# Delta heads of a hybrid decoder step: norms ahead, gates behind, steps placed anew

## The chip, the cores and the metric

The kernel runs on one core of one Trainium2 chip. The metric is the device time of one execution in microseconds. One execution was also recorded by the hardware profiler; all rows here are from that one.

## What is computed

One layer of a decoder trunk for 512 prompt tokens and 32 sample tokens (8 requests of 4), all float32: a projection, a gated delta rule in 8 heads beside a causal pooling, an output projection, then cross-attention into 256 memory tokens. The change touches the delta rule, cut here to what matters:

```python
qkv, conv_new = short_conv(proj[..., :QKV_W], conv_buf, conv_w)       # 4 taps, then SiLU
q = l2norm(q) * GDN_DK ** -0.5;  k = l2norm(k)                        # per head, 128 wide
beta = sigmoid(...);  g = -exp(a_log) * softplus(... + dt_bias)       # per head and token
gc = cumsum(g)                                                        # per chunk
low = einsum('ik,jk->ij', k * beta, k) * decay_strict
t_inv = triangular_solve(low + eye, eye)
u = t_inv @ (v * beta);  w = t_inv @ (k * beta * exp(gc))
a_intra = (q @ k.T) * decay_incl
# per chunk, in order:
v_new = u - w @ s
o = (q * exp(g)) @ s + a_intra @ v_new
s = s * exp(g_last) + k_dec.T @ v_new
o_a = rmsnorm(o, gdn_norm) * silu(z_a)
```

## The kernel before

TensorE multiplies 128 weight tiles of 2048 x 128, one after the other. Each is read by SP into one of four `raw` buffers (`load_ahead`, L219), rounded to its high half by ACT (`cast_high`, L229), its low half left over by VectorE (`split_low`, L238), and multiplied in three parts over 16 steps k (`multiply`, L250): 6 matmuls of 272 columns for each k. A tile writes banks 2 * (q % 2) and the next of PSUM tensor `pj`, and waits until the tile before last has been read from there (`pj_read`).

The head stage has four tiles for each head h, q = 0 to 3: its q, k, v and z columns. The delta rule of head n = h - 1 is worked out beside the tiles of head h, and that of the last head beside the first four tiles of the pool stage. Its small matmuls are functions made by `pe_delta`, and `PLACE` says behind which tile q and which k each stands in TensorE's order; `steps` hands them to `multiply`. They use PSUM tensor `dk`. On the other engines `act_delta`, `dve_delta` and `pool_delta` write out the order by hand, in a part for each q. Every engine works in the order written; semaphores alone tie them to each other.

For head n: ACT applies Silu to the convolved q, k, v and to z, squares q and k (L865); `norms` (L1094) sums the squares with a matmul of ones; ACT makes the inverse roots (Ln, Exp); VectorE makes the decay differences from `gcb` (L944, L945), multiplies k and q by the roots (L947); `gram` (L1100 to L1106) makes k k', k q' and k turned; VectorE makes `lt`, masks it and sums it to `comp` (L956 to L963). ACT stores `comp` to DRAM and loads it back spread over partitions as `rep` (L887, L889); VectorE solves the 16 x 16 blocks in 30 short steps (`substitute`, L923, L926) and spreads the result into `uu` (`spread`, L1033, L1035). `turn_u` (L1119), then three levels (`level_p` L1131, `level_u` L1143, L1146) with copies on ACT (L895, L898) and differences on VectorE (L983, L985) make the inverse of a chunk. Then comes the recurrence over the four chunks: `state_k` (L1153), `v_new` (L1165), `state_o` (L1176 to L1179), VectorE's `rr`, `vn` and `sst` between them, the sample tokens' steps, and `o_norm` (L1216), ACT's root of it (L910, L912), POOL's product with Silu(z) (L1083), and the gated output into `mixo` (L1027, L1028).

Beside this, `act_take` (L811 to L813) moves the products of q, k and v of head h out of PSUM into the one buffer `ext`. It waits for `ext_state`, which POOL gives (`pool_ext`, L792) once the convolution of the product before (`dve_conv`, L840 to L848) has read `ext`. SP loads the rows `gcb` and `betab` of head n (`sp_delta`, L1244) behind the weight load of q = 0, which waits until the tile before is done. VectorE's wait for both stands ahead of L944. VectorE's q = 3 part, where the change leaves it as it is:

```python
if c == 0:
    dve.tensor_copy(sst[:, 0, :], dk[:, 2, 0:P]).then_inc(s_ready, 1)
    split()
```

## Time and profile before

| | |
|---|---|
| median of 3 runs | 1847.74 us (1846.16 to 1848.2) |
| profiled execution, its own time | 1846.78 us |
| its span | 1844.7 us |
| TensorE matmul busy | 1746.2 us (95%) |
| VectorE, ScalarE, GpSimd busy | 801.7, 583.8, 168.9 us |
| mean granted TensorE clock | 0.981 |
| head stage and the first quarter of the pool stage | about 230 to 960 us of the span |

Busy means that an instruction of the engine runs. The granted clock is a share of full speed: 1.00 is 2.4 GHz, 0.50 is 1.2 GHz. Matmuls overlap, so the start of the next row tells more than a duration does.

### The profile page before, as it was taken

What the parts mean: (1) busy time and instruction counts of PE and PEld (TensorE: products, weight loads), DVE (VectorE), ACT (ScalarE), POOL (GpSimd) and SP (SyncE); (2) the same over time, 40 slices, a digit from 0 to 9 for tenths busy, and PEclk for the clock granted to TensorE, in tenths of its full rate; (3) what the DMA queues carried; (4) which work ended last, traced back from release to release, by engine and by line L of the source; (5) the groups of instructions that cost most, each with busy time, mean ns of one, the idle gap of its engine ahead of it and who ended that gap; (6) DMA issues with size and microseconds to landing.
All of it is one profiled execution on the core that took longest, in us unless ns stands there. A gap on an engine that the chain in (4) does not pass through costs nothing.

```text
span 1844.7 us, 32597 instructions
## 1 busy us (share of the span) xinstructions
PE 1746.2 (95%) x13536; PEld 1667.5 (90%) x13536; DVE 801.7 (43%) x1304; ACT 583.8 (32%) x880; POOL 168.9 (9%) x180
## 2 busy tenths in 40 slices
PE   6999999898998989889899999999999999999997
PEld 5999998898888989889899999999999997579997
DVE  5665445655555565555543344333211134332222
ACT  5554344241414324141432222222212223222222
POOL 0000000121111112111110000111000000001110
PEclk9999999999999999999999999999999999999999
DMA  7996733232413223241423233444443359533332
GB/s 217 272 255 192 204 105 94 62 107 62 117 38 107 82 62 106 60 120 37 118 63 101 75 100 106 141 140 129 127 133 91 114 199 394 178 89 100 106 98 103
DMA packets 323640, 230.75 MB, mean 125 GB/s; under 512 B 11001, under 2 KB 305666, under 8 KB 318098
## 3 DMA queue, kind: packets, MB, share of 16 engines
q1 hardware_dynamic: 321330, 224.19, 41.3%
q10 hardware_dynamic: 2240, 5.57, 1.1%
q8 instruction: 51, 0.84, 0.2%
q14 instruction: 19, 0.16, 0.0%
HBM read 204.47 MB, written 25.63 MB: 125 GB/s over the span
## 4 chain that ended last, share of the span: by engine, by line
PE 82%; DMA 7%; DVE 6%; ACT 3%; issue 2%; POOL 0%; DVEq 0%; SPq 0%; ACTq 0%; POOLq 0%
PE pj L250 63%; DMA rep<-rep_scratch 3%; PE dk L2021 2%; DMA out_dram<-mst 1%; DVE xs L926 1%; DVE xt L923 1%; PE pj L2040 1%; PE dk L1131 1%; PE dk L1146 1%; PE dk L1952 1%; PE dk L323 1%; PE dk L1094 1%; PE pj L1963 1%; PE dk L1571 1%; PE pj L2049 1%
## 5 line engine op out<-in xcount | busy, mean ns | idle before, releaser
L250 PE MATMUL pj<-a_hi,w_high 128*128 128x272 f32 x2560 | 556.2, 299 | 6.0 <-issue 4.2
L250 PE MATMUL pj<-a_hi,w_low 128*128 128x272 f32 x2560 | 534.1, 290 | 0.0
L250 PE MATMUL pj<-a_lo,w_high 128*128 128x272 f32 x2560 | 533.0, 290 | 0.0
L238 DVE TENSOR_TENSOR w_low<-w_raw,w_high 128x2048 fp32r<-128x2048 f32 x128 | 293.1, 2290 | 411.6 <-ACT w_high L229 411.4
L250 PEld LDWEIGHTS pj<-a_hi,w_high 128*128 128x128 f32 x2560 | 407.1, 191 | 16.7 <-issue 14.7
L250 PEld LDWEIGHTS pj<-a_lo,w_high 128*128 128x128 f32 x2560 | 407.6, 191 | 0.0
L250 PEld LDWEIGHTS pj<-a_hi,w_low 128*128 128x128 f32 x2560 | 404.6, 191 | 0.0
L229 ACT ACTIVATE w_high<-w_raw 128x2048 fp32r<-128x2048 f32 x128 | 244.4, 1910 | 38.5 <-PE pj L250 36.9
L250 PE MATMUL pj<-hm_hi,w_high 128*128 128x256 f32 x512 | 151.9, 297 | 0.4 <-DVE w_low L238 0.4
L250 PE MATMUL pj<-hm_hi,w_low 128*128 128x256 f32 x512 | 145.0, 283 | 0.0
L250 PE MATMUL pj<-hm_lo,w_high 128*128 128x256 f32 x512 | 145.0, 283 | 0.0
L250 PE MATMUL pj<-mix_hi,w_high 128*128 128x272 f32 x512 | 105.9, 288 | 0.0
L250 PE MATMUL pj<-mix_lo,w_high 128*128 128x272 f32 x512 | 105.6, 288 | 0.0
L250 PE MATMUL pj<-mix_hi,w_low 128*128 128x272 f32 x512 | 105.2, 287 | 0.0
L250 PEld LDWEIGHTS pj<-hm_hi,w_high 128*128 128x128 f32 x512 | 98.2, 192 | 1.3 <-DVE w_low L238 0.7
L250 PEld LDWEIGHTS pj<-hm_lo,w_high 128*128 128x128 f32 x512 | 98.4, 192 | 0.0
L250 PEld LDWEIGHTS pj<-hm_hi,w_low 128*128 128x128 f32 x512 | 98.1, 192 | 0.0
L250 PEld LDWEIGHTS pj<-mix_hi,w_high 128*128 128x128 f32 x512 | 80.5, 189 | 0.1
L250 PEld LDWEIGHTS pj<-mix_hi,w_low 128*128 128x128 f32 x512 | 80.3, 188 | 0.0
L250 PEld LDWEIGHTS pj<-mix_lo,w_high 128*128 128x128 f32 x512 | 80.1, 188 | 0.0
L1698 POOL TENSOR_TENSOR acc<-acc,sqx 128x544 f32<-128x544 f32 x32 | 47.2, 1475 | 351.1 <-ACT sqx L1655 164.8
L848 DVE SCALAR_TENSOR_TENSOR yq<-ext,hw,yq 128x568 f32<-128x568 f32 x72 | 64.7, 899 | 2.6
(374 smaller groups left out, 1783.5 us busy)
## 6 DMA issues: line engine op xcount, KB each, us to landing
w_raw<-in_w_in_dram SPq DMA_DIRECT2D x48, 1024.0 KB, 5.9
w_raw<-in_w_ck_dram SPq DMA_DIRECT2D x16, 1024.0 KB, 6.2
w_raw<-in_w_cv_dram SPq DMA_DIRECT2D x16, 1024.0 KB, 6.0
w_raw<-in_w_out_dram SPq DMA_DIRECT2D x16, 1024.0 KB, 6.1
w_raw<-in_w_cq_dram SPq DMA_DIRECT2D x16, 1024.0 KB, 5.9
w_raw<-in_w_co_dram SPq DMA_DIRECT2D x16, 1024.0 KB, 6.1
rep<-rep_scratch ACTq DMA_DIRECT2D x8, 640.0 KB
xr<-xT_scratch SPq DMA_DIRECT2D x16, 272.0 KB, 6.3
```

What stands on the lines that cost most here:

```text
L229: act.activation(high[q % 2][:], raw[q][:], ACT.Copy).then_inc(hi_cast, 1)
L238: dve.tensor_tensor(low[q][:], raw[q][:], high[q % 2][:].bitcast(F32), ALU.subtract).then_inc(lo_split, 1)
L250: mm = pe.matmul(pj[:, 2 * (q % 2) + b, 0:n], wt[:, k, :], x(k, o, n), start=(k == 0 and m == 0), stop=(k == KT - 1 and m == 2))
L323: mm = pe.transpose(dk[:, slot % 3, m * rows:(m + 1) * rows], src[0:rows, k * P:(k + 1) * P], ident[0:rows, 0:rows])
L848: a = dve.scalar_tensor_tensor(y, ext[:, j:j + YN], hw[:, j, q:q + 1], y, ALU.mult, ALU.add)
L923: eng.tensor_tensor(xt[:, :, j + 1:BLK], rep[:, j, :, j + 1:BLK], xs[:, :, j:j + 1].to_broadcast([P, CH + 1, BLK - 1 - j]), ALU.mult).then ...
L926: eng.tensor_tensor(xs[:, :, j + 1:BLK], xs[:, :, j + 1:BLK], xt[:, :, j + 1:BLK], ALU.add).then_inc(sub_step, 1)
L1094: mm = pe.matmul(dk[:, i, 0:HALF], ones, SQ[:, i // 2, (i % 2) * HALF:(i % 2 + 1) * HALF], start=True, stop=True)
L1131: mm = pe.matmul(chunk(dk[:, 0], c), ltm[:, c, :], tt_[:, c, :], start=True, stop=True)
L1146: mm = pe.matmul(chunk(dk[:, 2], c), p1[:, c, :], uu[:, c, :], start=True, stop=True)
L1698: pool.tensor_tensor(acc[:], acc[:], sqx[:], ALU.add).then_inc(acc_done, 1)
L2021: mm = pe.matmul(scp(h)[:, i // 2, (i % 2) * 256:(i % 2) * 256 + 256], qx[:, DT * h + d, i * P:(i + 1) * P], ktb[h % 2][:, d, :], start=(d ...
```

## The change

In TensorE's order, `norms` of the next head moves from tile 0 into tile 3 of the head before (behind k = 14), the output norm `o_norm` from the end of tile 3 into tile 0 of the next (k = 1), `gram` from tile 1 into tile 0 (k = 5), turning k becomes a step of its own, and all others get new places. ACT applies Silu to q and k in place in `yq` (`act_qk`, in tile 3 of the head before), takes Silu of z straight from PSUM in place of a copy, issues the store and load of `comp` in its q = 0 part with the cast between them, and takes tile 1 at the end of its q = 1 part instead of within q = 2. VectorE works on the sums and masks in q = 0, ahead of the split, and writes the gated output of the head before (`dve_gated`) there; the convolution of v moves from q = 3 to q = 0 of the next head, and in q = 1 the split goes behind `spread`. POOL's gate goes into q = 0 of the next head (`pool_gate`).

```diff
-            at_least(dve, qk_silu if q < 2 else vz_silu, h)
+            at_least(dve, kq_normed if q < 2 else v_silu, h)
...
+        def act_qk(act, m):
+
+            act.wait_ge(conv_done, 3 * m + 2)
+            act.activation(yq[:, 0:2, 0:SEQ], yq[:, 0:2, 0:SEQ], ACT.Silu)
+            act.activation(conv_sample2(), conv_sample2(), ACT.Silu).then_inc(qk_silu, 1)
+            act.wait_ge(qk_silu, m + 1)
+            at_least(act, vn_done, 4 * m)
+            act.activation(prompt2(SQ), yq[:, 0:2, 0:SEQ], ACT.Square)
+            act.activation(sample2(SQ), conv_sample2(), ACT.Square).then_inc(sq_done, 1)
...
+        def act_o_ln(act, m):
+            act.wait_ge(osum_done, m + 1)
+            act.activation(halves(rno[:]), dk[:, 0:2, 0:HALF], ACT.Ln, scale=1.0 / P, bias=eps_col).then_inc(oln_done, 1)
+
+        def act_o_exp(act, m):
+            act.wait_ge(oln_done, m + 1)
+            act.activation(rno[:], rno[:], ACT.Exp, scale=-0.5).then_inc(rno_ready, 1)
...
             if q == 0:
-                at_least(act, so_done, 4 * n)
-                act.wait_ge(conv_done, 3 * n + 3)
-                for y, o in ((yq[:, 0], kq[:, 1]), (yq[:, 1], kq[:, 0])):
-                    act.activation(o[:, 0:SEQ], y[:, 0:SEQ], ACT.Silu)
-                    a = act.activation(sample3(o), ext_sample(y)[:, :, 0:NT], ACT.Silu)
-                a.then_inc(qk_silu, 1)
...
-                act.preload_act_table_set("natural_log_exp_and_others")
-                cast()
-                rows()
                 act.wait_ge(ssq_done, n + 1)
-                act.activation(rn.rearrange("p (b m) -> p b m", b=4), dk[:, 0:4, 0:HALF], ACT.Ln, bias=eps_col).then_inc(ln_done, 1)
+                act.activation(prompt2(rn), dk[:, 0:2, :], ACT.Ln, bias=eps_col)
+                act.activation(rn[:, 2 * SEQ:2 * TOK], dk[:, 2, 0:2 * NS], ACT.Ln, bias=eps_col).then_inc(ln_done, 1)
...
+                act.activation(rn[:, 2 * SEQ + NS:2 * TOK], rn[:, 2 * SEQ + NS:2 * TOK], ACT.Exp, scale=-0.5).then_inc(rn_done, 1)
+                if not is_zero(n):
+                    act_o_ln(act, n - 1)
                 act.wait_ge(d_ready, n + 1)
                 act.activation(dd[:, 0, 0:SEQ], dd[:, 0, 0:SEQ], ACT.Exp)
                 act.activation(ds_[S_, :], ds_[S_, :], ACT.Exp).then_inc(d_exp, 1)
+                if not is_zero(n):
+                    act_o_exp(act, n - 1)
                 act.activation(gcb[:], gcb[:], ACT.Exp).then_inc(eg_ready, 1)
+                act.preload_act_table(ACT.Silu)
+                act.wait_ge(tile_done, 4 * (8 + n) + 4)
+                at_least(act, rz_ready, n)
+                act.activation(halves(zs[:]), product(3), ACT.Silu).then_inc(pj_read, 1)
+                act.wait_ge(comp_ready, n + 1)
+                act.dma_start(rep_d.rearrange("a (j f) -> (a j) f", j=BLK), comp[:].rearrange("p c i -> p (c i)")).then_inc(rep_stored, 16)
+                cast()
...
+                at_least(act, oa_done, n)
+                act.dma_start(rep[:].rearrange("p j c i -> p (j c i)"),
...
+                act.wait_ge(conv_done, 3 * n + 3)
...
+                act.activation(vs[:, 0:SEQ], yq[:, 2, 0:SEQ], ACT.Silu)
+                act.activation(sample3(vs), ext_sample(yq[:, 2])[:, :, 0:NT], ACT.Silu).then_inc(v_silu, 1)
+                rows()
             if q == 1:
                 cast()
-                act.wait_ge(comp_ready, n + 1)
-                act.dma_start(rep_d.rearrange("a (j f) -> (a j) f", j=BLK), comp[:].rearrange("p c i -> p (c i)")).then_inc(rep_stored, 16)
-                act.wait_ge(rep_stored, 16 * n + 16)
-                act.dma_start(rep[:].rearrange("p j c i -> p (j c i)"),
-                              rep_d.unsqueeze(1).to_broadcast([P // BLK, BLK, BLK * (CH + 1) * BLK])).then_inc(rep_loaded, 16)
                 rows()
+                act.wait_ge(t0_done, n + 1)
+                act.activation(tt_, dk[:, 0, :].rearrange("p (c n) -> p c n", c=CH), ACT.Copy).then_inc(t_ready, 1)
...
             if q == 2:
                 cast()
-                act.wait_ge(t0_done, n + 1)
-                act.activation(tt_, dk[:, 0, :].rearrange("p (c n) -> p c n", c=CH), ACT.Copy).then_inc(t_ready, 1)
                 for l in range(L0, LEVELS):
                     act.wait_ge(p1_done, NLEV * n + l - L0 + 1)
                     act.activation(p1, dk[:, 0, :].rearrange("p (c n) -> p c n", c=CH), ACT.Copy).then_inc(p1_ready, 1)
...
-                    if l == L0:
-                        late_take()
                 rows()
             if q == 3:
+                if not is_last(n):
+                    act_qk(act, n + 1)
                 act.wait_ge(so_done, 4 * n + 4)
...
                 act.activation(sqo[:, SEQ:TOK], os_, ACT.Square).then_inc(o_squared, 1)
-                act.wait_ge(osum_done, n + 1)
...
+                act.preload_act_table_set("natural_log_exp_and_others")
+                if is_last(n):
+                    act_o_ln(act, n)
+                    act_o_exp(act, n)
...
         def dve_delta(dve, n, q, split, conv):
 
             if q == 0:
-                split()
                 conv()
...
                 dve.wait_ge(rn_done, n + 1)
-                dve.tensor_tensor(kq[:, 0:2].rearrange("p r n -> p (r n)"), kq[:, 0:2].rearrange("p r n -> p (r n)"), rn,
+                dve.tensor_tensor(kq[:, 0:2, 0:SEQ], yq[:, 0:2, 0:SEQ], prompt2(rn), ALU.mult)
+                dve.tensor_tensor(kq[:, 0:2, SEQ:TOK].rearrange("p r (b t) -> p r b t", b=NB), conv_sample2(), sample2(rn),
...
-                dve.wait_ge(eg_ready, n + 1)
-                dve.wait_ge(kq_normed, n + 1)
-                dve.tensor_tensor(kq[:, 2], kq[:, 1], gcb[:], ALU.mult).then_inc(qg_ready, 1)
-            if q == 1:
                 kk = dk[:, 0:2, :].rearrange("p b (c n) -> p (b c) n", n=2 * P)
                 dve.wait_ge(kk_done, n + 1)
...
                 dve.tensor_reduce(comp[S_, CH, :], us[S_, :].rearrange("p (a i) -> p i a", i=BLK), AX_X, ALU.add).then_inc(comp_ready, 1)
+                if not is_zero(n):
+                    dve_gated(dve, n - 1)
                 dve.wait_ge(dmi_ready, n + 1)
...
+                split()
+                dve.wait_ge(eg_ready, n + 1)
+                dve.wait_ge(kq_normed, n + 1)
+                dve.tensor_tensor(kq[:, 2], kq[:, 0], gcb[:], ALU.mult).then_inc(qg_ready, 1)
+                dve.wait_ge(kt_done, n + 1)
...
                 dve.tensor_tensor(kd, dk[:, 3, :].rearrange("p (c n) -> p c n", c=CH),
...
                 dve.tensor_scalar(kds[S_, :], dk[S_, 2, P:2 * P], hc[S_, 2, 4:5], None, ALU.mult).then_inc(kd_ready, 1)
                 start_columns(dve)
-                split()
+            if q == 1:
                 dve.wait_ge(rep_loaded, 16 * n + 16)
                 substitute(dve, n)
                 spread(dve, n)
+                split()
...
                     if l == L0:
+                        split()
+                    if l == L0 + 1:
                         conv()
-                    if l == L0 + 1:
-                        split()
...
-                    if c == CONV_C:
-                        conv()
...
-                dve.wait_ge(rz_ready, n + 1)
...
+                if is_last(n):
+                    dve_gated(dve, n)
...
+        def dve_gated(dve, m):
+
+            dve.wait_ge(rz_ready, m + 1)
+            g = gain[:, G_GDN:G_GDN + 1]
...
+        def pool_gate(pool, m):
+
+            pool.wait_ge(rno_ready, m + 1)
+            pool.wait_ge(pj_read, 4 * (8 + m) + 4)
+            pool.tensor_tensor(rno[:], rno[:], zs[:], ALU.mult).then_inc(rz_ready, 1)
...
+                if not is_zero(n):
+                    pool_gate(pool, n - 1)
...
             def gram(pe):
                 pe.wait_ge(kq_normed, n + 1)
+                at_least(pe, oln_done, n)
...
+                pe.transpose(dk[S_, 2, P:2 * P], kq[:, 1, SEQ:TOK], ident).then_inc(kk_done, 1)
+
+            def turn_k(pe):
+                at_least(pe, oa_done, n)
                 for c in range(CH):
-                    mm = pe.transpose(chunk(dk[:, 3], c), chunk(kq[:, 0], c), ident)
-                mm.then_inc(kk_done, 1)
+                    mm = pe.transpose(chunk(dk[:, 3], c), chunk(kq[:, 1], c), ident)
+                mm.then_inc(kt_done, 1)
...
+        def norms(m):
+
+            def step(pe):
+                pe.wait_ge(sq_done, m + 1)
+                pe.wait_ge(cols_ready, 1)
+                at_least(pe, s0_new, m)
+                for i in range(2):
+                    pe.matmul(dk[:, i, :], ones, SQ[:, i * SEQ:(i + 1) * SEQ], start=True, stop=True)
+                pe.matmul(dk[:, 2, 0:2 * NS], ones, SQ[:, 2 * SEQ:2 * TOK], start=True, stop=True).then_inc(ssq_done, 1)
...
+        def o_norm(m):
+
+            def step(pe):
+                pe.wait_ge(o_squared, m + 1)
+                pe.wait_ge(s0_new, m + 1)
+                if not is_last(m):
+                    pe.wait_ge(ln_done, m + 2)
...
         PLACE = [
-            (0, 6), (1, 0), (2, 3), (1, 10),
-            (2, 5), (2, 7), (2, 8), (2, 10), (2, 12), (2, 14),
-            (3, 0), (3, 1), (3, 2), (3, 2), (3, 4), (3, 5), (3, 6), (3, 6), (3, 7),
-            (3, 8), (3, 9), (3, 10), (3, 10), (3, 11), (3, 12), (3, 12), (3, 15),
+            (0, 5), (0, 12), (1, 15), (1, 8),
+            (2, 1), (2, 3), (2, 4), (2, 6), (2, 8), (2, 10),
+            (2, 12), (2, 13), (2, 14), (2, 14), (3, 0), (3, 1), (3, 2), (3, 2), (3, 4),
+            (3, 5), (3, 6), (3, 7), (3, 7), (3, 8), (3, 9), (3, 10),
         ]
+        O_NORM_AT, NORMS_AT = 1, 14
         EXT_AT = {1: 6, 2: 12, 3: 4}
...
                 steps[q].setdefault(k, []).append(f)
+            if not is_zero(n):
+                steps[0].setdefault(O_NORM_AT, []).append(o_norm(n - 1))
+            steps[3].setdefault(NORMS_AT, []).append(o_norm(n) if is_last(n) else norms(n + 1))
...
-                        act_delta(act, h - 1, q, cast, rows, lambda: act_take(act, h, 1))
-                    if is_first(h) or q != 1:
+                        act_delta(act, h - 1, q, cast, rows)
+                    if q < 3:
                         act_take(act, h, q)
...
                             dve_conv(dve, h, q - 1)
+                        else:
+                            dve_conv(dve, h - 1, 2)
```

For the last head nothing follows, so its output norm, gate and gated output stay in its own q = 3 part.

## Rows read from the trace of the kernel before

**Rows 1.** Waits of TensorE, whole program: us in total, times, longest.

```profile
PE dk L1119 <- DVE smp L1035: 49.3, 8, 6.7
...
PE pj L250 <- DVE a_lo L2179: 1.8, 1, 1.8
```

**Rows 2.** Timeline of TensorE, one head: start us, us, line, operation [idle before].

```profile
550.73 1.08 PE L1216 MATMUL dk<-dd,cst 128*128 128x272 f32 x4
...
557.85 2.07 PE L1094 MATMUL dk<-sq,cst 128*128 128x272 f32 x8 [0.80 <-ACT sq L865]
...
567.28 1.89 PE L1100 MATMUL dk<-kq 128*128 128x256 f32 x8
...
590.99 1.12 PE L1119 MATMUL dk<-cst,x 128*128 128x128 f32 x4 [6.00 <-DVE smp L1035]
...
597.76 1.05 PE L1143 MATMUL dk<-x 128*128 128x128 f32 x8
...
611.01 0.38 PE L1165 MATMUL dk<-vbk,x 128*128 128x128 f32 x2
...
631.42 1.08 PE L1216 MATMUL dk<-dd,cst 128*128 128x272 f32 x4
```

**Rows 3.** Stretches: length, busy us of TensorE, granted clock, DMA share, GB/s.

```profile
350.30:356.30 6.00, 6.00 (x37) 0.71 0.01 3
...
591.00:597.00 6.00, 6.00 (x30) 0.57 0.00 0
...
913.40:919.50 6.10, 6.03 (x37) 0.70 0.00 0
...
1630.00:1632.00 2.00, 2.00 (x12) 0.60 0.00 0
```

**Rows 4.** Timeline of SP's queue, start of the first head and this head.

```profile
312.32 0.40 SPq L219 DMA_DIRECT2D w_raw<-in_w_in_dram  x1
...
314.55 0.43 SPq L1244 DMA_DIRECT2D betab<-row_scratch  x1
...
551.30 0.41 SPq L219 DMA_DIRECT2D w_raw<-in_w_in_dram  x1
...
554.11 0.35 SPq L1244 DMA_DIRECT2D betab<-row_scratch  x1
```

**Rows 5.** DMA issues, 551 to 573 us: KB, us from issue to landing.

```profile
betab<-row_scratch SPq DMA_DIRECT2D x1, 272.0 KB, 5.5
```

**Rows 6.** Timeline of VectorE in this head.

```profile
564.65 0.87 DVE L944 TENSOR_SCALAR dd<-gcb,hc 128x128 f32<-128x128 f32 x4
...
565.58 1.27 DVE L947 TENSOR_TENSOR kq<-kq,vbk 128x1088 f32<-128x1088 f32 x1
...
570.09 0.69 DVE L956 TENSOR_TENSOR lt<-dk,dd 128x512 f32<-128x512 f32 x1 [1.50 <-PE dk L1106]
...
583.10 0.24 DVE L923 TENSOR_TENSOR xt<-rep,xs 128x75 f32<-128x75 f32 x1 [5.27 <-DMA rep<-rep_scratch]
...
590.86 0.67 DVE L976 TENSOR_TENSOR vbk<-dk,hc 128x512 f32<-128x512 f32 x1
...
613.11 2.29 DVE L238 TENSOR_TENSOR w_low<-w_raw,w_high 128x2048 fp32r<-128x2048 f32 x1 [0.18 <-ACT w_high L229]
615.39 0.35 DVE L995 SCALAR_TENSOR_TENSOR rr<-dk,hc,vbk 128x128 f32<-128x128 f32 x1
```

**Rows 7.** Timeline of ScalarE in this head.

```profile
573.97 0.33 ACTq L887 DMA_DIRECT2D rep_scratch<-comp  x1
575.52 0.61 ACTq L889 DMA_DIRECT2D rep<-rep_scratch  x1
...
610.53 0.40 ACT L811 ACTIVATE ext<-pj 128x272 f32<-128x272 f32 x1 [2.55 <-PE pj L250]
...
611.15 1.93 ACT L229 ACTIVATE w_high<-w_raw 128x2048 fp32r<-128x2048 f32 x1
```

**Rows 8.** Timeline of GpSimd in this head.

```profile
595.12 0.21 POOL L792 COPY ext<-sct 128x24 f32 x1 [22.38 <-DVE yq L848]
```

## What the change will do to the time

> **What bounds the kernel now.** I read the waits of TensorE first. Over the whole program its one large wait is turn_u (L1119) for VectorE's spread (L1035): 49.3 us in 8 times, once per head [rows 1]. Then the timeline of TensorE over one head [rows 2]. I count from 550.73, where the last product matmul of the tile before has ended, and call it 0; the next head's zero is at 631.42, so a head takes 80.7. In it TensorE stood 6.0 ahead of 590.99 and 0.8 ahead of 557.85, and the rest is work. The clock rows [rows 3] show the second half of the price: behind the gap TensorE goes on at the lower level, 1.2 GHz, and the granted clock averages 0.57 over 591 to 597. In the first 6 us behind the eight gaps the mean is 0.51 to 0.76 (first and last stand); 1 minus the mean, times the 6 us, is what is lost: 2.6 here, 2.1 on average. So a head is 80.7 - 6.0 - 0.8 - 2.6 = 71.3 of plain work and 9.4 of standing and slow clock. The change can win at most 9.4 x 8 = 75 us. It removes no TensorE work: norms become 2 matmuls of 512 and one of 64 columns instead of 4 of 272, the same 1088 columns, 1.8 either way (L1094, less the overlap with the next row) [rows 2].
>
> The wait is the end of a chain that I call by its end, U, the moment the block inverses are spread: row copies, normed k and q, gram, masks and sums (comp), a trip to DRAM (rep), 30 short steps of substitute, spread. Now U is at 590.99 - 550.73 = 40.2.
>
> **The change, step by step.** The design places turn_u earlier: behind slot 15 of tile 1 instead of slot 3 of tile 2 (a slot is the 6 matmuls of one k; from 557.85 to 567.28 stand norms and 10 slots, so a slot is 0.76 and the 16 of a tile 12.1). Does U move as far? I follow the new order with durations of the old rows.
>
> 1. Row copies. VectorE reads gcb for d_ (L944) and waits for both copies. SP issues them behind the weight load that waits for the tile before, and the change leaves that alone. betab is issued 3.4 after zero and lands 5.5 later, at 8.9 [rows 4, 5]. For the first head, with no store of s ahead of it, it was 314.55 - 312.32 = 2.2 behind the weight load, itself 0.6 after zero: 2.2 + 0.6 + 5.5 = 8.3. The new order stores s some 4 us earlier, so I take 8.3 (7.7 to 9.4). Today this costs nothing, as VectorE comes there at 13.9 (564.65) [rows 6]. In the new order VectorE stands there from 0 on.
> 2. Normed k and q. d_ takes 0.93 (564.65 to 565.58), the product 1.27 plus a small one of 0.15, so kq is ready at 10.7. The norms themselves were made before and are not late. TensorE comes to gram (slot 5) at 6 x 0.755 + 0.9 for o_norm (L1216) = 5.4. **First stall: 5.3.**
> 3. gram to comp. From gram's start to lt it is 2.8 with the turning of k, which is now apart: 2.35. Then lt to comp_ready 3.9 (570.09 to 573.97) [rows 6, 7]: 16.9.
> 4. The trip. ACT issues the store, and now casts (1.93, L229 [rows 7]) before it issues the load; today the two issues are 1.55 apart, so this becomes 2.3: 19.2. From the load's issue to the first step of substitute it is 583.10 - 575.52 = 7.6. Beside it runs now the weight load of the next tile, which I give 1 (0 to 3): 27.8. substitute and spread take 7.9 (583.10 to 590.99): **U = 35.7**. That is only 4.5 earlier than today.
> 5. TensorE meanwhile: gram 2.2, ten slots and the turning of k, so tile 0 ends at 21.0; the low half of tile 1 is split only at 19.2 + 2.3 = 21.5, **stall 0.5**. With 12.8 of work it comes to turn_u at 34.3, **stall 1.4**. Then the split of tile 2 stands behind spread on VectorE, 2.29 [rows 6], so tile 2 starts at U + 2.35 = 38.05, **stall 1.95**.
> 6. Level one. In the new order ACT takes tile 1 out of PSUM (act_take) ahead of the cast of q = 2 and the copy p1; late_take is gone. act_take waits for ext_state from POOL, which waits for the conv of head h's q on VectorE, which stands behind split and vb. From U: split 2.35, then vb's start to the end of POOL's copy 4.5 (590.86 to 595.33) [rows 6, 8], the take 0.6 (610.53 to 611.15), the cast 1.9, p1 about as long as the take, 0.6, and 0.1 for the last hand-over: U + 10.1 = 45.8. TensorE comes to level_u(4) at 38.05 + 3.9 = 42.0. **Stall 3.8.**
> 7. From there to the next zero. Today level_u(4) starts at 597.76, 47.0 after zero, of which 47.0 - 9.4 = 37.6 is work. The new order has 4 slots (3.0) and the norms (1.8) less before it, so 32.8, and 71.3 - 32.8 = 38.5 behind it.
> 8. v_new(1). The steps of the recurrence move four slots up, so state_o(0) lies in tile 2, but split() still stands in VectorE's q = 3 part behind the first copy of sst (L1011), and it needs the cast that ACT can only begin when tile 2 is done. v_new(1) needs rr, which is behind that split. Today tile 3 starts one slot before 611.01, at 610.25; take at 610.53, cast at 611.15, split at 613.11, rr at 615.39 plus 0.35 [rows 2, 6, 7]: 5.5 after the tile's start. Today v_new(1) is behind slot 4 and waits for nothing; in the new order it is behind slot 0, at 0.8. **Stall 4.7**, and this one does not depend on any DMA.
>
> Sum: 45.8 + 38.5 + 4.7 = 89.0 against 80.7, so +8.3 a head before the clock. What goes: 9.4. What comes: 5.3 + 0.5 + 1.4 + 1.95 + 3.8 + 4.7 = 17.7.
>
> Clock. Gaps of 5.3 and 4.7 are near the 6.2 (49.3 / 8) that brought it down 8 times in 8, and it came down once for less: waits of 1.8 and less stand ahead of the stretch 1630 to 1632, where the mean is 0.60 [rows 1, 3]. So I take a fall for gram, where it delays the chain, and for v_new(1), and for level_u(4) in half of the heads: 2.5 x 2.1 = 5.25 a head (bounds 0 and 6.3). Seven heads have all of it: 7 x (8.3 + 5.25) = 95. The eighth runs beside the pool stage, without conv and take ahead of p1: 8.3 - 3.8 + 4.2 = 8.7. Together +103.6. The profiled execution took 1846.8 (1844.7 of it span), the median of the runs is 1847.7, 0.9 above it: **1951** on the runs.
>
> What costs nothing: Silu in place and z from PSUM shorten ACT's list, but ACT's length is in none of the steps above; the table loads stay two a head; dve_gated lies behind comp_ready while the trip runs. Between d_ready (9.3) and the read of z stand ACT's exponentials, a table load and POOL's gate, all ops of one pass over 544 columns, and there are 11.7 until tile 1 needs the bank at 21.0; were that not enough, each us over it would be a us of stall.
>
> A rule of the skill on the trip: the Trainium skill, DMA: Bandwidth & Descriptors, section Queues, rings and completion order, says that each DMA engine takes turns between the queues it has work for, a packet at a time. The table goes through ACT's queue and the weights through SP's, and no stretch of this trace has them together. By that rule the overlap could cost more than my 1 us; it is the third rival.
>
> **The rivals.**
> - *The clock stays up.* The same stalls with no fall: 7 x 8.3 + 4.5 = 62.6, so 1910. For it: the gaps are shorter than those seen. Against: the fall ahead of 1630. Chance 0.15.
> - *U comes early enough (faster).* Were the row copies and the trip short enough, all but step 8 would be hidden: period = U + 10.1 + 38.5 + 4.7 + 2.1 = U + 55.4, which beats 80.7 from U = 25.3 down; with U below 23 only v_new(1) is left, 71.3 + 4.7 + 2.1 = 78.1, -2.6 a head, 1827. For it: gram's placement only makes sense so. Against: U would have to lie 10 below what rows of durations give. Chance 0.06.
> - *The trip is stretched by the weight load.* The weight load is issued at 21.5, when 5.3 of the table's 7.6 are left (19.2 to 26.8). If sharing stretches these by three quarters, 4 instead of my 1, the table lands 3 later: 7 or 8 times, +22, 1973. For it: two large transfers at once, where today they are apart. Against: nothing that the rows show. Chance 0.14.
> - *The reorder does next to nothing.* The stalls replace each other one for one, if conv or split were not in the way as I read them: within 4 us of before. Chance 0.02.
>
> **How the numbers follow.** Forecast 0.63, rivals 0.15, 0.06, 0.14, 0.02. The range runs from 1905 (no clock fall, rows at 7.7) to 1978 (all three falls, trip stretched). Faster by over 0.2% 0.06, within 0.2% 0.02, slower by over 0.2% 0.92; 0.2% is about what a measurement of this kernel tells from no change.
>
> **What would show it.** In the profile after: TensorE waits once per head at gram for VectorE's kq (5), at level_u for ACT's p1 (4), at v_new(1) for rr (5), and shortly at turn_u and at the start of tile 2 for w_low; VectorE waits for the row copies until 8; and the granted clock falls up to three times a head, not once. If gram starts at 5 to 6 after zero, step 1 is wrong; if v_new(1) has no wait, step 8 is, and the time would be 45 lower.

## The result, and the profile after

| | before | after |
|---|---|---|
| median of the runs | 1847.97 us (1846.16 to 1849.18, 4 runs) | 1941.31 us (1940.09 to 1944.51, 4 runs) |
| profiled execution | 1846.78 us | 1944.51 us |
| its span, mean granted clock | 1844.7 us, 0.981 | 1942.7 us, 0.966 |

After stands to before as 1.0509 (95%: 1.049 to 1.0527). The change makes the kernel 5% slower; the prediction was 1951 (1905 to 1978).

The waits of TensorE in the kernel after, whole program (us in total, times, longest):

```profile
PE dk L1132 <- DVE kq L971: 43.0, 8, 5.7
PE dk L1200 <- DVE rr L1023: 38.0, 8, 4.8
PE dk L1178 <- ACT x L930: 22.2, 7, 3.2
...
PE pj L250 <- DVE w_low L238: 9.4, 8, 1.5
```

Where one wait of 49.3 stood [rows 1] there are now three large ones and a small one: gram for the normed k and q, v_new(1) for rr, level_u(4) for ACT's copy p1, and the start of tile 2 for its split weights. The wait of turn_u is down to 0.2 in one head, so the change did what it says: TensorE no longer waits for spread. It waits in four other places.

One head on TensorE, after (start us, us, line, operation, idle before it). I count from 592.73 as zero, where the last product matmul of the old tile (L250, started at 592.48) is done; the next zero is at 684.93, so this head takes 92.2 where the one in [rows 2] took 80.7.

```profile
594.23 1.08 PE L1271 MATMUL dk<-sqo,cst 128*128 128x272 f32 x4
...
603.82 3.78 PE L1132 MATMUL dk<-kq 128*128 128x256 f32 x8 [5.51 <-DVE kq L971]
...
629.42 0.60 PE L1154 MATMUL dk<-cst,x 128*128 128x128 f32 x4
631.37 0.52 PE L250 MATMUL pj<-a_hi,w_high 128*128 128x272 f32 x2 [1.35 <-DVE w_low L238]
...
638.74 1.16 PE L1178 MATMUL dk<-x 128*128 128x128 f32 x8 [3.19 <-ACT x L930]
...
662.70 0.80 PE L1200 MATMUL dk<-rr,x 128*128 128x128 f32 x2 [4.77 <-DVE rr L1023]
```

The bracketed numbers are the three stalls and the short one. The durations tell a second thing: gram's 8 matmuls took 3.78 here and 1.89 in the old kernel [rows 2], twice as long, so TensorE came out of the gap at the lower of its two levels, 1.2 GHz.

Stretches of 6 us behind gaps in the kernel after (length, busy us of TensorE, granted clock, DMA share, GB/s): gram, level_u(4) and v_new(1) of this head, then level_u(4) of the next.

```profile
603.80:609.80 6.00, 5.99 (x20) 0.51 0.00 0
...
638.70:644.70 6.00, 5.96 (x51) 1.00 0.00 0
662.70:668.70 6.00, 6.00 (x31) 0.59 0.00 0
730.05:736.05 6.00, 6.00 (x28) 0.51 0.00 0
```

Read over all eight heads in this way, the clock fell behind gram in 8 of 8 (lost 2.6 us each: 1 minus the granted clock, times 6), behind v_new(1) in 8 of 8 (2.2 each) and behind level_u(4) in 6 of 7 (2.1 each; this head is the exception). That is 50.3 us, against 16.7 behind the eight gaps of the kernel before [rows 3].

The ledger, whole program: waits 43.0 + 38.0 + 22.2 + 9.4 + 0.2 = 112.8 came. Of the kernel before, 49.3 went, and with it the wait of the norms, which are now made in time:

```profile
PE dk L1094 <- ACT sq L865: 5.4, 7, 0.8
```

That is +58.1 of waits. Slow clock +33.6. Together +91.7; the span grew by 98.0. The 6.3 that are left, 0.8 a head, are neither in the list of waits nor behind the large gaps; E6 finds them again as plain work of the new order.

Now the engines behind the stalls. VectorE in the same head (same columns):

```profile
601.48 0.87 DVE L967 TENSOR_SCALAR dd<-gcb,hc 128x128 f32<-128x128 f32 x4 [10.12 <-DMA betab<-row_scratch]
...
608.31 0.69 DVE L976 TENSOR_TENSOR lt<-dk,dd 128x512 f32<-128x512 f32 x1 [4.55 <-PE dk L1136]
...
613.59 2.29 DVE L238 TENSOR_TENSOR w_low<-w_raw,w_high 128x2048 fp32r<-128x2048 f32 x1 [1.00 <-ACT w_high L229]
615.80 0.72 DVE L992 TENSOR_TENSOR kq<-kq,gcb 128x544 f32<-128x544 f32 x1
...
621.26 0.24 DVE L948 TENSOR_TENSOR xt<-rep,xs 128x75 f32<-128x75 f32 x1 [3.75 <-DMA rep<-rep_scratch]
...
659.88 2.50 DVE L238 TENSOR_TENSOR w_low<-w_raw,w_high 128x2048 fp32r<-128x2048 f32 x1 [5.87 <-ACT w_high L229]
662.31 0.34 DVE L1023 SCALAR_TENSOR_TENSOR rr<-dk,hc,vbk 128x128 f32<-128x128 f32 x1
```

VectorE stands from the tile's end until 601.48, 8.75 after zero, for a row copy. In [rows 6] the same step (L944) came at 13.9 and found the copy there. The last two rows are the third stall: rr, 0.34 long, runs right behind a split of 2.50 that had to wait 5.87 for ScalarE's cast, and TensorE starts 0.05 after rr.

ScalarE in this head, at the trip to DRAM and at level_u:

```profile
611.11 0.33 ACTq L910 DMA_DIRECT2D rep_scratch<-comp  x1
611.64 1.92 ACT L229 ACTIVATE w_high<-w_raw 128x2048 fp32r<-128x2048 f32 x1 [4.53 <-DVE comp L983]
612.63 0.62 ACTq L914 DMA_DIRECT2D rep<-rep_scratch  x1
...
635.65 0.40 ACT L817 ACTIVATE ext<-pj 128x272 f32<-128x272 f32 x1 [4.99 <-POOL ext L804]
...
636.27 1.92 ACT L229 ACTIVATE w_high<-w_raw 128x2048 fp32r<-128x2048 f32 x1
638.07 0.61 ACT L930 ACTIVATE x<-dk 128x512 f32<-128x512 f32 x1
```

The last three are the chain of the second stall: the take waits for GpSimd's copy, the cast follows, and only then p1, which ends at 638.68, right before TensorE's 638.74.

### The profile page after: what moved, and what is told of

Same layout as the page of the kernel before. It is cut to its first block, busy times and chain, and to the rows that moved or that the text cites. A ratio compares the mean times of both kernels' runs of the same rounds, so it can differ in the third digit from the quotient of the medians.

```text
span 1942.7 us, 32612 instructions
## 1 busy us (share of the span) xinstructions
PE 1784.6 (92%) x13520; PEld 1688.9 (87%) x13520; DVE 782.7 (40%) x1312; ACT 582.2 (30%) x887; POOL 164.4 (8%) x180
## 4 chain that ended last, share of the span: by engine, by line
PE 76%; DMA 9%; DVE 8%; issue 3%; ACT 3%; SPq 1%; DVEq 0%; POOL 0%; ACTq 0%; POOLq 0%
PE pj L250 57%; DMA rep<-rep_scratch 3%; DMA betab<-row_scratch 2%; ACT w_high L229 2%; PE dk L1132 2%; DVE w_low L238 2%; PE dk L2084 1%; DMA out_dram<-mst 1%; PE dk L1181 1%; PE pj L2103 1%; DVE xs L951 1%; DVE xt L948 1%; PE dk L2015 1%; PE dk L1178 1%; PE dk L323 1%
## 5 line engine op out<-in xcount | busy, mean ns | idle before, releaser
L250 PE MATMUL pj<-a_hi,w_high 128*128 128x272 f32 x2560 | 559.7, 300 | 16.6 <-DVE w_low L238 9.0
L250 PE MATMUL pj<-a_hi,w_low 128*128 128x272 f32 x2560 | 534.7, 291 | 0.0
L250 PE MATMUL pj<-a_lo,w_high 128*128 128x272 f32 x2560 | 534.5, 291 | 0.0
L250 PEld LDWEIGHTS pj<-a_hi,w_high 128*128 128x128 f32 x2560 | 408.1, 192 | 29.0 <-issue 16.5
L250 PEld LDWEIGHTS pj<-a_lo,w_high 128*128 128x128 f32 x2560 | 409.1, 192 | 0.0
L250 PEld LDWEIGHTS pj<-a_hi,w_low 128*128 128x128 f32 x2560 | 405.8, 191 | 0.0
L250 PE MATMUL pj<-hm_hi,w_high 128*128 128x256 f32 x512 | 151.6, 296 | 0.4 <-DVE w_low L238 0.4
L250 PE MATMUL pj<-hm_hi,w_low 128*128 128x256 f32 x512 | 144.9, 283 | 0.0
L250 PE MATMUL pj<-hm_lo,w_high 128*128 128x256 f32 x512 | 144.8, 283 | 0.0
L250 PE MATMUL pj<-mix_hi,w_high 128*128 128x272 f32 x512 | 105.9, 288 | 0.0
L250 PE MATMUL pj<-mix_lo,w_high 128*128 128x272 f32 x512 | 105.5, 288 | 0.0
L250 PE MATMUL pj<-mix_hi,w_low 128*128 128x272 f32 x512 | 105.2, 287 | 0.0
L250 PEld LDWEIGHTS pj<-hm_hi,w_high 128*128 128x128 f32 x512 | 97.9, 191 | 1.3 <-DVE w_low L238 0.7
L250 PEld LDWEIGHTS pj<-hm_lo,w_high 128*128 128x128 f32 x512 | 98.2, 192 | 0.0
L250 PEld LDWEIGHTS pj<-hm_hi,w_low 128*128 128x128 f32 x512 | 98.0, 191 | 0.0
L250 PEld LDWEIGHTS pj<-mix_hi,w_high 128*128 128x128 f32 x512 | 80.5, 189 | 0.1
L250 PEld LDWEIGHTS pj<-mix_hi,w_low 128*128 128x128 f32 x512 | 80.3, 188 | 0.0
L250 PEld LDWEIGHTS pj<-mix_lo,w_high 128*128 128x128 f32 x512 | 80.0, 188 | 0.0
L1132 PE MATMUL dk<-kq 128*128 128x256 f32 x64 | 30.1, 650 | 43.0 <-DVE kq L971 43.0
```

Of the source, the lines that this page charges most:

```text
L250: mm = pe.matmul(pj[:, 2 * (q % 2) + b, 0:n], wt[:, k, :], x(k, o, n), start=(k == 0 and m == 0), stop=(k == KT - 1 and m == 2))
L1132: pe.matmul(dk[:, c // 2, (c % 2) * 256:(c % 2) * 256 + 256].rearrange("p (r n) -> p r n", r=2), chunk(kq[:, 1], c), kq[:, 0:2, c * P:(c + ...
```

## Experiments

E1 to E4 each take one wait out of the kernel after and leave the rest. Their predicted worth comes from the waits above and one clock fall. The rival for each is that the wait is only handed on to the next step in line.

**E1. The split behind the recurrence.** Step 8 by itself.

```
                     if c == 0:
                         dve.tensor_copy(sst[:, 0, :], dk[:, 2, 0:P]).then_inc(s_ready, 1)
-                        split()
                     else:
...
+                    if c == 3:
+                        split()
```

> The changed kernel with one edit: VectorE's split of the next head's first tile moves from behind the first sst copy (c = 0) to behind the last (c = 3). My theory (each stall has its own cause in the order of one engine): TensorE's wait at v_new(1) for rr (38.0 us in 8) disappears and with it the clock fall behind it (clock 0.59 over 6 us, 2.1 to 2.5 a head), so 1941 - 38 - 17 to 20 = 1884 to 1887. Rival (the stalls are echoes of one late chain through the row copies, and what is taken away in tile 3 comes back at the next gram): 1941 within 5. A third outcome, the wait goes and the clock falls all the same somewhere near: about 1903.

Measured: 1893.16 us (1888.43 to 1896.94), 1.0239 of before (1.0212 to 1.0265); 48 less than after. Waits of TensorE in E1:

```profile
PE dk L1133 <- DVE kq L971: 43.0, 8, 5.9
PE dk L1179 <- ACT x L930: 20.6, 7, 3.2
PE pj L250 <- DVE w_low L238: 10.6, 8, 1.5
...
PE dk L1189 <- DVE sst L1041: 2.7, 8, 0.4
```

The wait for rr is gone, 2.7 for sst (0.3 a head) came, and the others stand as they were. So this stall has nothing to do with gram, the trip or any DMA, and its end isn't handed on. The time is some 7 above the expectation: waits less by 34 and slow clock less by 20 make 54, and the span shrank by 49. The 5 us between them, 0.6 a head, are taken up again at E7.

**E2. The take of tile 1 behind p1.** The order of the kernel before, on ScalarE alone.

```
                     act.activation(p1, ...).then_inc(p1_ready, 1)
+                    if l == L0:
+                        late_take()
...
-                    if q < 3:
+                    if q < 3 and (is_first(h) or q != 1):
                         act_take(act, h, q)
```

> The changed kernel with one edit: ACT takes tile 1 out of PSUM behind the first copy p1 again, not ahead of the cast of q = 2. My theory: the wait at level_u for p1 (22.2 us in 7) goes to nearly nothing and nothing comes in its place, since ACT has the cast done 3.2 us after U and TensorE comes to level_u at U + 6.3; the clock did not fall there, so only the wait is won: 1941 - 22 = 1919. Rival (VectorE's convolution is what level one waits for, through the take or without it): the wait moves to another product of the levels, 1935 to 1941.

Measured: 1916.17 us (1911.62 to 1919.07), 1.0368 (1.0343 to 1.0394); 25 less than after. The wait at level_u (22.2) is gone; gram's 44.0, rr's 38.0 and the split's 9.5 stand. Slow clock behind the gaps fell from 50.3 to 42.2. Waits less by 20.9 and 8.1 of clock make 29.0; the span shrank by 29.7. The clock is what the expectation missed: it was read from the one head in which it hadn't fallen. So the stall at level_u was ScalarE's order, the take with its wait standing ahead of p1.

**E3. The split of tile 2 ahead of the wait for rep.**

```
             if q == 1:
+                split()
                 dve.wait_ge(rep_loaded, 16 * n + 16)
                 substitute(dve, n)
                 spread(dve, n)
-                split()
```

> The changed kernel with one edit: in VectorE's q = 1 part the split of tile 2 stands ahead of the wait for rep, not behind spread. My theory: the wait at the start of tile 2 for w_low (9.4 us in 8) goes, U comes 0.6 later at most, and all behind it (vb, conv, take, p1) comes 2.3 earlier, so a head is 1.7 shorter: 1941 - 8 x 1.7 = 1927. Rival (level_u's wait is for ACT's cast alone): only the 9.4 are won, and level_u's wait grows by as much: 1936 to 1941.

Measured: 1933.82 us (1933.19 to 1939.1), 1.0463 (1.0446 to 1.0481); 7.5 less than after, where I expected 14. The waits went as expected: 9.4 at the tile's start gone but for 0.4, level_u down from 22.2 to 19.5. The rest is in the clock rows of E3 (gram, level_u(4) and v_new(1) of one head; columns as above):

```profile
602.22:608.22 6.00, 6.00 (x19) 0.50 0.00 0
635.57:641.57 6.00, 6.00 (x37) 0.72 0.00 0
661.15:667.15 6.00, 6.00 (x30) 0.57 0.00 0
```

Here the clock fell behind all 23 gaps, and deeply behind gram: 54.8 us lost, 4.5 more than in the kernel after. Waits less by 10.8 and clock more by 4.5 make -6.3; the span shrank by 5.5. So of the 14 expected the waits gave 11, and the clock took 4.5 of them back. Behind level_u(4) it fell after gaps of 2.6 to 2.8 in 7 of 7 heads here, but after gaps of 3.0 to 3.2 in 4 of 6 in E1 and in 2 of 5 in E4; and a gap of 1.4 to 1.6 at the start of tile 2 brought it down twice in each of those two. The length of a gap alone didn't tell whether it falls.

**E4. The row copies ahead of the weight load.** Step 1 by itself.

```
         def sp_delta(sp, n, q):
             if q == 0:
-                at_least(sp, s_ready, 4 * n)
...
-                for i, o in enumerate((gcb, betab)):
-                    sp.dma_start(o[:], row_d[i, ...]).then_inc(row_loaded, 16)
...
                 for q in range(4):
+                    if q == 0 and not is_first(h):
+                        sp_row_copies(sp, h - 1)
                     load_ahead(sp, "head", h, q)
```

(`sp_row_copies` holds the lines taken out of `sp_delta`.)

> The changed kernel with one edit: SP issues the two row copies ahead of the weight load of q = 0, right behind the store of s, some 4 us before the tile before is done. My theory: the wait at gram (43.0 us in 8) and the clock fall behind it go; gram starts at 5.4 after zero, U at 28.6 (comp 10.6, load issued 12.1, landed 20.5, 8.1 for substitute and spread), level_u(4) at U + 9.3 still waits about 3.4, v_new(1) 4.75 and its clock fall stay: 83.6 a head for 92.2, so 1941 - 69 = 1872. Rival (the echo theory: this chain is the one cause): all waits go, 71.5 to 73 a head, about 1785.

Measured: 1886.91 us (1882.06 to 1890.48), 1.0217 (1.0193 to 1.024); 54 less than after. Waits of TensorE, then the row copies on SP, the step on VectorE that waits for them, and gram, in one head of E4 (zero at 568.06):

```profile
PE dk L1200 <- DVE rr L1023: 38.0, 8, 4.8
PE dk L1178 <- ACT x L930: 19.0, 7, 3.2
PE pj L250 <- DVE w_low L238: 11.8, 12, 1.5
...
PE dk L1154 <- DVE smp L1066: 4.4, 8, 0.8
```

```profile
563.61 0.39 SPq L1310 DMA_DIRECT2D out_dram<-s  x1
...
565.22 0.59 SPq L1304 DMA_DIRECT2D betab<-row_scratch  x1
```

```profile
571.62 0.88 DVE L967 TENSOR_SCALAR dd<-gcb,hc 128x128 f32<-128x128 f32 x4 [4.92 <-DMA betab<-row_scratch]
```

```profile
573.95 2.00 PE L1132 MATMUL dk<-kq 128*128 128x256 f32 x8 [0.31 <-DVE kq L971]
```

Gram starts at 5.9, 0.3 behind its slot, instead of 11.1; its wait is gone but for 0.7 in all, and its clock fall with it. Everything behind it moved up, and level_u(4) still waited up to 3.2, since its chain hangs on the same U. I expected 15 less. The clock still fell at level_u or at the split in part of the heads, 6.8 us that I hadn't counted; turn_u waited 4.4 in all; and the 0.8 a head of the ledger, another 6, are missing from the expected 83.6 too. The copies landed 6.4 after the issue, behind the store of s, 512 KB, issued 1.6 ahead of the second (betab then came at 3.6 after zero, not at 2), but that cost gram only the 0.7. Waits less by 38.9 and clock less by 26.8 make 65.7; the span shrank by 62.5.

**E5. The same row edit in the kernel before.**

> The kernel before the change with the one edit of e4: the row copies ahead of the weight load of q = 0. My theory: nothing, since VectorE comes to the copies at 13.9 after zero there and they landed at 8.9; the wait at turn_u stays 49: 1848 within 4. Rival (the copies behind the weight load cost something by themselves, by holding the queue or the buffers): faster by several us, or slower because the weight load of tile 3 starts some 2.5 us later.

Measured: 1848.2 us (1846.82 to 1851.47, 10 runs), 1.0001 (0.9991 to 1.001). The wait at turn_u is 51.1. The late copies cost nothing in the old order, and 54 us in the new one: a fact of the order, not of the copies.

**E6. All four edits together** in the kernel after.

> The changed kernel with all four edits of e1 to e4: row copies ahead of the weight load, split of tile 2 ahead of the wait for rep, the take of tile 1 behind the first p1, the split of the next head's first tile behind the last sst. My theory: none of the four stalls is left, no clock fall either, at turn_u 0.3 to 1 remains, so a head takes 71.5 to 72.5 for 80.2 before the change: 1848 - 8 x 8 = 1784 (1776 to 1795). Rival (a chain on VectorE takes over once the four are gone, since its order in q = 1 and q = 2 is unchanged in length): U and level one wait 3 or more, the clock falls again in some heads, 1805 to 1830.

Measured: 1791.16 us (1790.24 to 1793.63), 0.9692 (0.9673 to 0.9711). What is left of the waits in the heads:

```profile
PE dk L1157 <- DVE smp L1069: 3.7, 6, 1.2
...
PE dk L1191 <- DVE sst L1043: 2.7, 8, 0.4
```

The mean granted clock is 0.996. A head takes 73.1 (the mean of the first six), and the waits left in the heads are 1.0 of it, so plain work is 72.1 where I had read 71.3 out of [rows 2]. This is the 0.8 a head that the ledger left over, and most of why the time is 7 above the expected 1784. Why the same matmuls take 0.8 longer in the new order no run here shows. So the new order is 3% better than the old one, once four steps on other queues are put where it needs them.

**E7 and E8. All but one.** E7 is E6 with the split back ahead of rr, E8 is E6 with the row copies back behind the weight load.

> e6 with the split of the next head's first tile left where the change leaves it (behind the first sst copy): three of the four edits. It is the one stall alone, in a kernel that has no other. My theory: 4.75 of waiting at v_new(1) and a clock fall of 2.1 to 2.5 behind it in each of 8 heads: 1791 + 38 + 17 to 20 = 1846 to 1849, so this one leftover line would cost all that the rest of the change brings. Rival (the clock does not fall for one gap of 4.75 a head; it fell in the changed kernel because gram's gap was near): 1829.

> e6 with the row copies left behind the weight load: the other three edits. My theory: gram waits 5.4 with a clock fall of 2.3, half a us or so at turn_u, nothing else: 6.4 a head over e6, so 1791 + 51 = 1842. Rival (with the other three gone the late chain is absorbed by the slack that they had made): below 1825. That would mean that e4's gain was not the row copies' own.

E7: 1835.61 us (1833.86 to 1837.4), 0.9936 (0.992 to 0.9953). The wait for rr is back with 38.0 in 8 heads, and the clock fell behind it in 8 of 8, as in this head:

```profile
608.20:614.20 6.00, 6.00 (x32) 0.63 0.00 0
```

The windows sum to 16.4 of slow clock. E7 came 44 above E6, where I expected 55 and the rival without a fall 38. The wait less that of sst, plus the slow clock, is 38.0 - 2.7 + 16.4 = 51.7, and the span grew by 46.2. This is the same 5 to 6 us that E1 left open, and the rows from v_new(1) to the norms place most of it, here in a head of E6 and then the same head of E7:

```profile
585.06 0.38 PE L1203 MATMUL dk<-rr,x 128*128 128x128 f32 x2
...
602.99 1.88 PE L1262 MATMUL dk<-sq,cst 128*128 128x512 f32 x4
```

```profile
608.20 0.80 PE L1202 MATMUL dk<-rr,x 128*128 128x128 f32 x2 [4.77 <-DVE rr L1025]
...
627.50 1.88 PE L1261 MATMUL dk<-sq,cst 128*128 128x512 f32 x4
```

The stretch takes 17.9 in E6 (17.8 to 17.9 in its first seven heads) and 19.3 in this head of E7 (18.6 to 20.0, mean 19.0). So behind the gap the slow clock made a head 1.1 longer, where its window says 16.4 / 8 = 2.05. 0.3 of the difference is sst's wait, which stands in E6 and not here; the other 0.6, 5 us in 8 heads, is slow clock that the stretch didn't feel. It may have covered waits of the recurrence too short for the list; that isn't shown. What is settled by E1 and E7 is that the split ahead of rr costs a wait and a fall in each head.

E8: 1844.92 us (1844.45 to 1846.85, 10 runs), 0.9991 (0.9981 to 1.0001). Gram's wait is back with 42.0. It came 54 above E6, where I expected 51. This one step, two copies of 272 KB on the wrong side of a 1 MB load, turns a kernel that is 3% better than before into one that can't be told from it.

**E9. The row copies ahead of the store of s as well**, on top of E6.

```
             sp.dma_start(t["delta_prompt"]...).then_inc(s_stored, 16)
+            if more:
+                sp_row_copies(sp, n + 1)
             sp.wait_ge(s0_new, n + 1)
             sp.dma_start(t["delta_sample"]...).then_inc(s0_stored, 16)
```

> e6 with the row copies one place further ahead on SP's queue, before the store of s (512 KB), which in e6 goes out 1.05 us ahead of them and shares the engines with them. My theory: they land 2 to 3 us earlier, gram's and turn_u's last waits (0.7 and 3.7 us in total) go: 1786 to 1790. Rival (the store of s is now late and the weight load of tile 3 with it): no gain, 1791 to 1795.

Measured: 1786.74 us (1785.43 to 1788.91), 0.9675 (0.9659 to 0.9691). In one head of E9 the copies are issued 4 us and 3.6 us ahead of the store:

```profile
523.41 0.38 SPq L1307 DMA_DIRECT2D gcb<-row_scratch  x1
523.98 0.35 SPq L1307 DMA_DIRECT2D betab<-row_scratch  x1
527.54 0.41 SPq L1315 DMA_DIRECT2D out_dram<-s  x1
```

and betab lands 4.2 after its issue (4.4 in the median of the heads, against 5.8 in E6). So the store ahead of them does delay the copies. But the expected gain didn't come that way: turn_u still waits 3.5 (3.7 in E6), only gram's 0.7 went down to 0.2, and a head takes 73.2 (73.1 in E6). The landing of the copies was no longer what TensorE waited for. E9 has the lowest median, 60 us below the kernel before as it ran beside it (1847.2), but its ratio to before and that of E6 have overlapping intervals, so that it is faster than E6 isn't shown.

## Why the prediction was right

The forecast was 1951, the runs gave 1941; in profiled executions +103.6 against +97.7. The mechanism held for the large stalls, but that the sum came so close is in part luck, since errors in it cancel: the waits that came were forecast as 17.65 x 8 - 3.8 = 137 and were 113, 25 less; against that the slow clock was 8 more than forecast, plain work 6 more, and what went 4 less (71 for 75). Step by step, in us after zero of a head:

| step | forecast | this head after |
|---|---|---|
| 1: betab landed | 8.3 | 8.75 |
| 2: gram starts; its stall | 10.7; 5.3 | 11.1; 5.5 (mean 5.4) |
| 3: comp ready | 16.9 | 18.4 |
| 4: rep's load issued | 19.2 | 19.9 |
| 4: substitute begins | 27.8 | 28.5 |
| 5: turn_u starts; its stall | 35.7; 1.4 | 36.7; none |
| 5: tile 2 starts; its stall | 38.05; 1.95 | 38.6; 1.35 (mean 1.2) |
| 6: level_u(4) starts; its stall | 45.8; 3.8 | 46.0; 3.2 |
| 8: stall of v_new(1) | 4.7 | 4.77 |
| head | 94.3 with clock | 92.2 (mean of the first six 93.3) |

**Steps 1, 2 and 8 held** to within 0.5, and E4 and E1 show their causes each alone. They carried the verdict: two steps that the change leaves where they are, on SP and on VectorE, which the old order had covered and the new one doesn't.

**Step 4 was right in sum, not in its terms.** I let the load of rep wait for the cast, 2.3 from issue to issue. The load was issued at 612.63 while the cast ran from 611.64 to 613.56, 1.5 behind the store as before [rows 7]. And comp was 1.5 late: gram 0.4 late, 4.5 from its start to lt (603.82 to 608.31) where I had worked it out at full clock as 2.35, and 2.8 from lt to the store (611.11) where the old rows gave 3.9. So one error took 0.8 off and the other put 1.5 on. The 1 us for the overlap with the weight load was about right: 8.6 from the load's issue (612.63) to substitute (621.26), against 7.6 in the head of [rows 6]. Over all eight heads it is 8.1 to 8.8, mean 8.4, against 7.4 to 8.0, mean 7.7; the weight load is issued 3.8 to 4.6 behind that of rep now and was issued 6.3 to 6.6 behind it before, so that the two met only at the end. That the overlap is the cause is read from this, and no run takes it away by itself.

**Step 5 was over-counted.** I had both a stall of TensorE at turn_u and a clock fall at gram, as if they added up. They don't: while TensorE is ahead of U, a slow clock behind gram only uses up time that it would have stood at turn_u. The clock lost 2.9 behind gram in this head, and turn_u, which was to wait 1.4, didn't wait. Where gram has neither gap nor fall, in E4 and E6, the wait at turn_u is back, with 4.4 and 3.7 in all. Likewise no stall of 0.5 at tile 1. In all heads 0.2 came of the forecast 1.4 x 8 = 11, and 9.4 of (0.5 + 1.95) x 8 = 19.6.

**Step 6** was sized 10.1 from U; it was 46.0 - 36.7 = 9.3. E2 shows its cause. Of the 3.8 a head, 3.2 came.

**The clock**: I took 2.5 falls of 2.1 a head. It was 22 falls in 8 heads, 2.75, of 2.3 (50.3 / 22). I had given level_u's gap half a chance; it had 6 of 7. So the clock was 42 in the forecast and 50.3 in the trace, and this makes up for a part of step 5.

**The rivals.** That the clock stays up (1910) fell: 22 of the 23 large gaps brought it down. That U comes early enough (1827) fell in the kernel as changed, since U was 36.7. But it was a real case: E7, in which all is hidden but the wait of v_new(1), is what that rival described, and it ran at 1836, below the kernel before, with 79.2 a head (the rival had 78.1). E6, which has rr freed too, goes below it. The stretch of the trip by the weight load would have been 4; it was 1. The weight load was issued at 617.09, 24.4 after zero and not at 21.5, and substitute began at 621.26, so the two loads were in flight together for 4.2 us. The rule of the Trainium skill, DMA: Bandwidth & Descriptors, section Queues, rings and completion order, that an engine takes turns between its queues a packet at a time, isn't contradicted; sharing costs something here, but far less than a doubling of the shared stretch.

## What to carry to other kernels

When steps are moved earlier on the bottleneck engine, follow each of them back through the in-order lists of the other queues: a load behind a load, a copy behind a wait, or a short vector step behind a split of weights that used to be covered becomes the new bound, and here four such places cost 150 us together (1941 against 1791); taken out one at a time they give 54, 48, 25 and 7.5, 135 in all. Before giving up a reorder that came out slower, list the waits it created and move each one's blocker; the sum may be positive although each edit by itself still leaves a kernel slower than before. And price a stall with the clock behind it, but don't add a slow clock to a stall that comes later in the same chain: the first eats the second.

## What the runs showed that I had not expected

**A DMA issue on ScalarE's queue passes a running activation.** In the rows of ScalarE above the load of rep is issued at 612.63, 1.0 into a cast that lasts until 613.56; E4 has the same (a cast at 580.23 of 1.91, the issue at 581.22). A cast placed between two issues didn't delay the second: from the issue of the store to that of the load it is 1.5 in 7 of the 8 heads after (1.9 in one), as before without the cast.

**VectorE beside GpSimd.** The product of 544 columns (kq times gcb) took 1.56 in the kernel before and 0.72 in the kernel after; the small mask operation of 32 x 32 took 1.27 and 0.17. The rows of before, VectorE and then GpSimd:

```profile
567.02 1.56 DVE L951 TENSOR_TENSOR kq<-kq,gcb 128x544 f32<-128x544 f32 x1 [0.17 <-ACT gcb L883]
...
571.51 1.27 DVE L960 TENSOR_TENSOR smp<-smp,cst 32x32 f32<-32x32 f32 x1
```

```profile
566.62 1.39 POOL L1057 TENSOR_TENSOR dd<-dd,betab 128x512 f32<-128x512 f32 x1 [11.78 <-ACT smp L882]
...
571.03 1.71 POOL L1065 TENSOR_TENSOR ltm<-lt,cst 128x512 f32<-128x512 f32 x1 [0.60 <-DVE smp L957]
```

and of after, where GpSimd has nothing to do at either time:

```profile
609.73 0.17 DVE L980 TENSOR_TENSOR smp<-smp,cst 32x32 f32<-32x32 f32 x1
```

(the product, L992 at 615.80, stands in the rows above). In both slow cases a two-input operation of GpSimd was running when VectorE's began. The mask operation ends at 572.78, GpSimd's at 572.74: it looks like a wait for the other, not like a slower rate. The Trainium skill, GPSIMD Engine Reference, section Specifications, says that GpSimd shares VectorE's way into SBUF and that the two contend where a VectorE instruction has two SBUF inputs; these rows agree. Not every overlap costs that much, though. In the kernel after, a small product of VectorE begins 0.10 into an operation of GpSimd and still takes 0.21:

```profile
603.55 0.21 DVE L971 TENSOR_TENSOR kq<-yq,vbk 128x64 f32<-128x64 f32 x1
```

```profile
603.45 1.44 POOL L1094 TENSOR_TENSOR dd<-dd,betab 128x512 f32<-128x512 f32 x1 [11.86 <-ACT smp L901]
```

That the overlap is the cause in the two slow cases is read from the rows and not tested by itself. The mask operation is the 1.1 that lt to the store was shorter than the old rows said, and so a part of why steps 3 and 4 came out close in spite of gram's slow clock.
